# Experts of a mixture layer run in pairs on column halves of TensorE, with unsplit 32-bit weights

## What was changed

The weights of the experts are no longer split. They arrive in a ring of twelve slots of 1 MB, which lies over the old ring's buffers and three more megabytes that the attention part uses; half a slot (512 KB) holds weights of the pair's first expert, the other half those of its second. Tokens are gathered by expert: 64 slots for each, 256 slots at a time for four experts, in the high and the low part of the token values. The first expert of a pair uses output rows 0 to 63 (columns 0 to 63 of the array), the second 64 to 127, and their matmuls are plain 32-bit ones. Each pair's result is split in high and low and scattered into sums that stay in four PSUM banks through the whole stage. The branch for overflow now runs if an expert has over 64 tokens. The rest of the kernel still splits its weights.

```diff
+S_LAYER = [C_LAYER[0], C_LAYER[0] + C_MOE]
+NSPLIT = S_LAYER[1] + C_MOE
+def split_source(c):
+    return c if c < S_LAYER[1] else c + 3 * NE
+CAP = 64
+NPAIR = NE // 2
+NHALF = NPAIR // 2
+PARTS = 6
+LAYER_PARTS = NPAIR * PARTS
+SLOTS = 12
+SLOT_SHIFT = 9
+def slot_of(i):
+    return (i + SLOT_SHIFT) % SLOTS
+def expert_up(l, e):
+    return C_LAYER[l] + C_MOE + (3 * e - 1 if e else 0)
+def expert_down(l, e):
+    return C_LAYER[l] + C_MOE + (3 * e + 4 if e < NE - 1 else 3 * NE - 1)
+def part_source(l, i, half):
+    pair, j = i // PARTS, i % PARTS
+    e = 2 * pair + half
+    if j < 4:
+        return expert_up(l, e) + j // 2, j % 2 * (CH // 2)
+    return expert_down(l, e), (j - 4) * (CH // 2)
...
+        slot = [over(f"expert_part{i}", [P, CH], F32, (ring_at if i < 9 else ch_at - 9 * 4 * CH) + i * 4 * CH)
+                for i in range(SLOTS)]
+        tok_high = over("tok_high", [P, NT, D], F32R, v_at)
+        tok_low = over("tok_low", [P, NT, D], F32R, gh_at)
+        xg = [over(f"slots_x{i}", [P, KT, 4 * CAP], F32, xh_at + i * 4 * KT * 4 * CAP) for i in range(2)]
+        pick = over("pick", [P, 2, NT, 4 * CAP], F32R, probs_at)
+        spread = over("spread", [P, 2, NT, P], F32R, sm_at)
+        ys_high = over("pair_result_high", [P, D], F32R, rope_b_at)
+        ys_low = over("pair_result_low", [P, D], F32R, zm_at)
+        hidT = over("hid_turned", [P, 2, P], F32, c_tok_at)
+        turner = over("turner", [P, NT, P + 2 * NE], F32R, c_tok_at + 4 * 2 * P)
+        m_gate, m_hidden = gate[:, 0, :], conv[:, 0, :]
...
-            def load(c, u):
-                n = (WIDTH.get(c, CH) if isinstance(c, int) else CH) // 2
-                whole_c = stream[bass.ds(c, 1)].squeeze(0) if not isinstance(c, int) else stream[c]
+            def load(c):
+                u = c % RING
+                n = WIDTH.get(c, CH) // 2
+                if S_LAYER[1] <= c < S_LAYER[1] + RING:
+                    sync.wait_ge(part_used, LAYER_PARTS - SLOT_SHIFT + u + 1)
                 for part in range(2):
                     cols = slice(part * n, part * n + n)
                     sync.wait_ge(w_low, 2 * c - 2 * RING + part + 1)
-                    sync.dma_start(raw[:, u, cols], whole_c[:, cols]).then_inc(half_in[u][part], 16)
-            whole = NCHUNK // RING
+                    sync.dma_start(raw[:, u, cols], stream[split_source(c)][:, cols]).then_inc(half_in[u][part], 16)
+            def load_part(l, i):
+                at = slot_of(i)
+                if i >= SLOTS:
+                    sync.wait_ge(part_used, LAYER_PARTS * l + i - SLOTS + 1)
+                elif at >= 3 * RING:
+                    sync.wait_ge(s_done, 32 + 8 * (l + 1))
+                else:
+                    final = S_LAYER[l] + C_MOE - 1
+                    final -= (final - at) % RING
+                    if at < RING:
+                        sync.wait_ge(w_low, 2 * final + 2)
+                    else:
+                        sync.wait_ge(chunk_used, final + 1)
+                for half in range(2):
+                    c, lo = part_source(l, i, half)
+                    sync.dma_start(slot[at][:, half * CH // 2:(half + 1) * CH // 2], stream[c][:, lo:lo + CH // 2])\
+                        .then_inc(slot_in[at][half], 16)
             sync.wait_ge(w_low, 2)
-            for c in range(RING, 2 * RING):
-                load(c, c - RING)
-            with sync.Fori(2, whole) as i:
-                for u in range(RING):
-                    load(i * RING + u, u)
-            for c in range(whole * RING, NCHUNK):
-                load(c, c % RING)
+            for c in range(RING, S_LAYER[1]):
+                load(c)
+            for i in range(LAYER_PARTS):
+                load_part(0, i)
+            for c in range(S_LAYER[1], NSPLIT):
+                load(c)
+            for i in range(LAYER_PARTS):
+                load_part(1, i)
...
+                for p in range(NPAIR):
+                    half_group = p // 2 + 1
+                    act.wait_ge(part_used, LAYER_PARTS * l + PARTS * p + 4)
+                    if p0 + p:
+                        act.wait_ge(m_hid, p0 + p)
+                    nc.scalar.activation(m_gate, B[0][:, 0:DE], ACT.Silu).then_inc(m_silu, 1)
+                    if p + 1 < NPAIR:
+                        spread_copy(p + 1)
+                    act.wait_ge(m_tr, p0 + p + 1)
+                    nc.scalar.activation(hidT[:, :, :], B[0][:, 0:2 * P].rearrange("p (k s) -> p k s", k=2), ACT.Copy)\
+                        .then_inc(m_turned, 1)
+                    if half_group < NHALF:
+                        slots_even(half_group, 2 * (p % 2), B[1])
+                    act.wait_ge(part_used, LAYER_PARTS * l + PARTS * (p + 1))
+                    for half in range(2):
+                        nc.scalar.activation(ys_high[:, half * 512:(half + 1) * 512], B[2 + half][:, :], ACT.Copy)\
+                            .then_inc(ys_high_ready, 1)
...
+                link(tt(A3(19, EG), A3(10, EG), A3(17, EG), ALU.add))
+                tt(by_group(members), groups(5), inner(19), ALU.mult).then_inc(members_ready, 1)
+                token_low(1)
+                dve.wait_ge(members_ready, l + 1)
+                dve.wait_ge(place_done, l + 1)
+                link(stt(pos, B[1][:, 0:NT * NE], 1.0, members, ALU.add, ALU.mult))
+                picks(0)
...
+            def picks(half_group):
+                for t in range(NT):
+                    lo = t * NE + 4 * half_group
+                    ins = tt(pick[:, half_group % 2, t, :].rearrange("p (e j) -> p e j", e=4),
+                             cs("slot", 1, CAP + 1).unsqueeze(1).broadcast_to([P, 4, CAP]),
+                             pos[:, lo:lo + 4].unsqueeze(2).broadcast_to([P, 4, CAP]), ALU.is_equal)
+                ins.then_inc(pick_ready, 1)
...
+                for p in range(NPAIR):
+                    half_group = p // 2 + 1
+                    dve.wait_ge(m_silu, p0 + p + 1)
+                    dve.wait_ge(comb_ready, p0 + p + 1)
+                    stt(m_hidden, m_gate, comb[:, p:p + 1], B[0][:, DE:2 * DE], ALU.mult, ALU.mult).then_inc(m_hid, 1)
+                    if p + 1 < NPAIR:
+                        combined(p + 1)
+                    for half in range(2):
+                        dve.wait_ge(ys_high_ready, 2 * (p0 + p) + half + 1)
+                        cols = slice(half * 512, (half + 1) * 512)
+                        tt(ys_low[:, cols], B[2 + half][:, :], ys_high[:, cols].bitcast(F32), ALU.subtract).then_inc(ys_ready, 1)
+                    if half_group < NHALF:
+                        slots_odd(half_group, 2 * (p % 2) + 1, B[1])
+                    if p % 2 and (p + 3) // 2 < NHALF:
+                        picks((p + 3) // 2)
+                add()
...
-                def up(e, c, off, g, between=None):
-                    for j in range(2):
-                        s = (c + j) % RING
-                        low_half(c + j, 0, off)
-                        if e is None:
-                            pe.wait_ge(gx_low, 2 * g0 + j + 1)
-                        elif j == 0:
-                            pe.wait_ge(m_hid, e)
-                        for kk in range(4):
-                            k = 4 * j + kk
-                            if kk == 2:
-                                low_half(c + j, 1, off)
-                            x_of = slice((g % 2) * P, (g % 2 + 1) * P)
-                            ins = product(B[4][:, :], xh[:, k, x_of], xl[:, k, x_of],
-                                          wh[:, s, kk * 512:(kk + 1) * 512], wl[:, s, kk * 512:(kk + 1) * 512],
-                                          k == 0, k == KT - 1)
-                        ins.then_inc(chunk_used, 1)
-                        if j == 0 and between is not None:
-                            between()
...
+                def arrived(i, half):
+                    pe.wait_ge(slot_in[slot_of(i)][half], 16 * (LAYER_PARTS // SLOTS * l + i // SLOTS + 1))
+                def gather(half_group, j, o, sources):
+                    n = 4 * (l * NHALF + half_group) + j
+                    for kk in range(2):
+                        k = 2 * j + kk
+                        for src in sources:
                             for t in range(NT):
+                                ins = mm(o[:, kk * 4 * CAP:(kk + 1) * 4 * CAP], src[:, t, k * P:(k + 1) * P],
+                                         pick[:, half_group % 2, t, :], start=kk == 0 and t == 0 and src is tok_high,
+                                         stop=t == NT - 1 and src is tok_low, skip_group_check=True)
+                    return ins
+                def next_slots(half_group, j):
+                    n = 4 * (l * NHALF + half_group) + j
+                    pe.wait_ge(pick_ready, l * NHALF + half_group + 1)
+                    pe.wait_ge(x_even, (n + 1) // 2)
+                    pe.wait_ge(x_odd, n // 2)
```

(223 more changed lines are left out.)

304 lines of the change are left out of this document (106 added, 198 removed).

## The computation

```python
g = argmax(x @ w_group + b_group)                # one of 4 groups for each token
first, second = top2((x @ w_expert + b_expert)[experts of g])   # two of its 8 experts
for e in (first, second):
    h[token] += group_share * share[e] * ((silu(x @ w_gate[e]) * (x @ w_up[e])) @ w_down[e])
# w_gate[e], w_up[e]: 1024 x 256; w_down[e]: 256 x 1024; 3 MB for an expert, 96 MB for a layer
```

## Where the time went without the edit

| what | value |
|---|---|
| time, median of 3 runs | 1576.71 us (1571.78 to 1602.54) |
| the profiled execution: its span | 1572.8 us |
| TensorE busy (PE) | 1491.2 us, 95% |
| VectorE busy (DVE) | 1150.1 us, 73% |
| ScalarE busy (ACT) | 939.3 us, 60% |
| read from memory | 334.72 MB, 213 GB/s over the span |
| mean granted TensorE clock | 0.977 |
| weight split, VectorE part (L712) | 630 times, 742.2 us |
| weight split, ScalarE part (L358) | 630 times, 635.7 us |

### One profiled run, no edit

How to read it: one execution, slowest core, us unless ns; L and a number is a source line. 1 busy time by engine, 2 the same in 40 slices (tenths; PEclk the granted TensorE clock), 3 DMA queues, 4 the chain that set the end, 5 groups by cost and what they waited for, 6 DMA issues and landing times.

```text
span 1572.8 us, 24649 instructions
## 1 busy us (share of the span) xinstructions
PE 1491.2 (95%) x8036; PEld 1259.3 (80%) x8036; DVE 1150.1 (73%) x1885; ACT 939.3 (60%) x1522; POOL 32.5 (2%) x68
## 2 busy tenths in 40 slices
PE   7998999999999999989979999999899899999997
PEld 5877999988778999977768787878678778787875
DVE  6665666667676666665778898999666589898896
ACT  5354554454455544456457877777555367677774
POOL 0000000000010000010000000000000000000000
PEclk9999999999999999999999999999997899999998
DMA  8522655545414555541329999999521379998994
GB/s 327 168 79 81 202 174 184 191 159 176 145 50 151 176 188 191 181 158 60 130 86 327 363 312 352 317 363 343 206 94 50 111 258 350 313 361 314 347 345 184
DMA packets 92191, 336.84 MB, mean 214 GB/s; under 512 B 10512, under 2 KB 10640, under 8 KB 91984
## 3 DMA queue, kind: packets, MB, share of 16 engines
q1 hardware_dynamic: 92016, 335.51, 61.5%
q0 software_dynamic: 96, 0.30, 0.1%
HBM read 334.72 MB, written 1.05 MB: 213 GB/s over the span
## 4 chain that ended last, share of the span: by engine, by line
PE 85%; DVE 6%; ACT 4%; issue 2%; DMA 2%; POOL 1%; DVEq 0%; ACTq 0%; SPq 0%; POOLq 0%
PE bank L1248 24%; PE bank L1250 23%; PE bank L1249 23%; PE bank L1367 2%; PE bank L1477 2%; DVE w_low L712 2%; PE bank L1488 2%; PE bank L1375 1%; DMA raw<-stream 1%; ACT w_high L358 1%; PE bank L1300 1%; PE bank L1522 1%; PE bank L1311 1%; PE bank L1324 1%; ACT tok L368 1%
## 5 line engine op out<-in xcount | busy, mean ns | idle before, releaser
L712 DVE TENSOR_TENSOR w_low<-raw,w_high 128x1024 fp32r<-128x1024 f32 (+1 forms) x630 | 742.2, 1219 | 178.7 <-ACT w_high L358 176.3
L358 ACT ACTIVATE w_high<-raw 128x1024 fp32r<-128x1024 f32 (+1 forms) x630 | 635.7, 1051 | 109.0 <-PE bank L1250 70.0
L1248 PE MATMUL bank<-w_high,x_high 128*128 128x512 f32 (+1 forms) x928 | 375.7, 405 | 6.8 <-DVE rope_b L983 3.2
L1250 PE MATMUL bank<-w_high,x_low 128*128 128x512 f32 (+1 forms) x928 | 363.8, 392 | 0.0
L1249 PE MATMUL bank<-w_low,x_high 128*128 128x512 f32 (+1 forms) x928 | 361.7, 390 | 0.0
L1248 PEld LDWEIGHTS bank<-w_high,x_high 128*128 128x128 f32 x928 | 175.5, 189 | 45.4 <-issue 8.7
L1250 PEld LDWEIGHTS bank<-w_high,x_low 128*128 128x128 f32 x928 | 175.2, 189 | 38.3
L1248 PE MATMUL bank<-x_high,w_high 128*128 128x256 f32 (+1 forms) x712 | 201.8, 283 | 4.0 <-DVE x_low L731 3.8
L1249 PEld LDWEIGHTS bank<-w_low,x_high 128*128 128x128 f32 x928 | 175.9, 190 | 34.5 <-issue 1.4
L1250 PE MATMUL bank<-x_high,w_low 128*128 128x256 f32 (+1 forms) x712 | 201.3, 283 | 0.0
L1249 PE MATMUL bank<-x_low,w_high 128*128 128x256 f32 (+1 forms) x712 | 201.3, 283 | 0.0
(11 more groups left out here) (240 smaller groups left out, 1406.4 us busy)
## 6 DMA issues: line engine op xcount, KB each, us to landing
raw<-stream SPq DMA_DIRECT2D x628, 512.0 KB, 5.7
const_sb<-const SPq DMA_DIRECT2D x1, 2070.0 KB, 13.1
residual<-x SPq DMA_DIRECT2D x2, 512.0 KB, 4.0
final_gain<-fgain SPq DMA_DIRECT2D x2, 512.0 KB, 10.4
out<-residual SPq DMA_DIRECT2D x2, 512.0 KB, 2.6
small_sb<-small SPq DMA_DIRECT2D x1, 765.0 KB, 5.5
rope_a<-router POOLq DMA_DIRECT2D x2, 144.0 KB, 3.4
const_sb<-const SPq DMA_DIRECT2D x1, 136.0 KB, 4.3
```

What stands on the lines that cost most here:

```text
L358: nc.scalar.activation(wh[:, u, cols], raw[:, u, cols], ACT.Copy).then_inc(w_high, 1)
L712: tt(wl[:, u, cols], raw[:, u, cols], wh[:, u, cols].bitcast(F32), ALU.subtract).then_inc(w_low, 1)
L1248: mm(o, ah, bh, start=start, stop=False, **kw)
L1250: return mm(o, al, bh, start=False, stop=stop, **kw)
```

## Expected

TensorE was taken to bound the expert stages before, the weights after, at 280 us a layer; 35 us less for the first layer and 30 us for the second, 65 us in all, gave 1512 us, between 1478 and 1565 us.

## On the chip

The kernel now needs 6.1% less time.

The changed kernel takes 1476.52 us (median of four runs, 1470.64 to 1481.78). The ratio to the kernel before is 0.939, with a 95% interval of 0.9345 to 0.9436: about 6% faster. The ratio leaves out two slower executions of the kernel before, 1596.36 and 1602.54 us, beside its fast ones of 1571.78 and 1576.71 us. The profiled execution has a span of 1468.8 us against 1572.8 us, so the traces differ by 104.0 us.

What follows compares the result with a forecast made beforehand.

Steps and rivals of the forecast that it cites:

- TensorE is the bound before: Expert stage before: TensorE busy 286.5 of 287 us, tighter than the transfers at a DMA share of 0.94.
- The cost of a pair of experts: Expert stage after: 11.1 us of 32-bit products plus scatter, gather, spread and transposes, 15.6 us a pair, 250 us for 16.
- the weights then set the pace: Expert stage after: 100.7 MB of weights a layer at an estimated 360 GB/s take 280 us, more than TensorE's 250 us.
- the early start: Before each expert stage: weights start once the output projection leaves the ring, 12 MB ahead during routing, using the slow 30 us.
- The sum: Both layers: 35 us less for the first and, by an estimate, 30 us for the second, 65 us in all.
- longer route: Ahead of the expert stage: the longer route and the doubled gather, about 5 us, hide behind the weights.
- the start near 785 us: First layer: weight transfers can start near 785 us, when the output projection leaves the ring; last weights land near 1068 us.
- The strongest way to slower: Expert products: column halves do not overlap, 22.3 + 4.5 us a pair, near 1840 us; slower by over 2% had chance 0.16.

## Looking back

### Why the kernel became faster, and where the forecast was off

**The main cause of the measured 6% is that TensorE, which paces the expert stages before and after, has less to do for each pair of experts, and that holds only because the two experts of a pair run on the two column halves at the same time.** The products of a pair with its weights were 72 one-pass products of 512 columns before, one every 0.23 us, 16.6 us; now they are 24 32-bit products, which take 7.0 + 3.6 = 10.6 us. An expert stage took 306 and 308 us before and 253 us each after, which is the whole difference of the traces. With nothing changed but the order of the products in a pair, first all of one expert and then all of the other, the kernel took 1699.19 us, 222 us more than with the halves interleaved and 8% more than before the change. 32-bit products on half an array, taken alone, are a loss; two halves at once make them a gain.

**That TensorE is the bound before: right.** It was busy for 286.5 of 287 us there. The 437 us of VectorE and 358 us of ScalarE work that the change removes went by unseen, as the forecast said: TensorE's work is what the stage's time follows.

**The cost of a pair of experts, 15.6 us with overlapping halves, 250 us for the 16 pairs of a stage: right.** Two pairs take 31.89 us, so 15.94 us each, and the stage 253 us. The forecast counted 11.1 us for the 32-bit products, and they take 10.6 us; it counted no wait, and there are 1.51 us every second pair for the last gathered values from VectorE. In the products 32 records of 512 columns took 7.02 us, 0.22 us each, while one half alone, seen in the kernel that ran the experts' products one after the other, started a record every 0.43 us. The Trainium skill, "TensorEngine Tiling (Array Packing)", Overview, gives a theoretical factor of up to 2 for a dimension of at most 64; by these two paces the factor is 1.95, so the trace agrees.

**That the weights then set the pace, at 360 GB/s and 280 us a layer: wrong, and this is the step that failed.** The figure was worked out as 338 GB/s over a DMA share of 0.94. The stage after the change moved 394 GB/s, itself a demand (12.6 MB for two pairs in 31.9 us), and with the low halves of the gather and the scatter left out 409 GB/s at a share of 1.03. With all of one expert's products ahead of the other's the DMA engines moved 280 GB/s at a share of 0.79, and 280 / 0.79 = 354 would again have promised a limit that 409 disproves: the share of busy time does not fall in proportion when transfers are asked for less often. The 338 GB/s of before were what TensorE asked for, not what memory could give. The direct test is that leaving a quarter of the bytes unmoved changed nothing: 1477.26 us against 1476.52 us. What sets the pace after the change is TensorE's chain of 15.94 us a pair, 253 us a stage. The Trainium skill, "HBM Reference", Specifications (TRN2), has about 358 GB/s as a core's share with both cores of a pair streaming and about 425 GB/s for a core alone; here one core runs, and the 409 GB/s lie on the side of the second figure. An estimate by the 425 GB/s of the Trainium skill would have been 237 us for 100.7 MB, below TensorE's 250 us.

**That much of the gain comes from the early start, with 12 MB ahead: wrong in size.** The transfers do start early and move 406 GB/s during the routing. But a ring of half the size took 1481.19 us, 5 us more, and its expert stage took the same 253 us. As the weights can flow faster than TensorE uses them, a head start buys little.

**The sum.** The forecast took 35 us off the first stage's end and 30 us off the second. With the stage at TensorE's own 253 us, from a first product 4.9 us later, it is 48 us at the end of the first stage and 56 us from there to the end. The 4.9 us of longer route, which the forecast let hide behind the weights, were paid in full. That the forecast came this close is in part luck: its two misses on the weights ran against each other. At 280 us a layer they were 27 us slower than the stage turned out, and the start near 785 us, 29 us ahead of the measured first product, took about as much off again.

**The strongest way to slower, the halves not overlapping, at 1840 us: the right danger, and not met.** Of what was tried it was the one thing that turned the sign: the kernel that takes most of the overlap away stands at 1699 us. Part of the overlap remains in that kernel: its `up` product takes 12.26 us, where 32 records at 0.43 us would be 13.8 us. With the overlap gone at both switches of a pair as well, 3.1 us a pair, the time would be near 1797 us by an estimate from these figures, not far from the 1840 us.

What stays open: how fast the stage would be if TensorE did not wait. Leaving the low parts out of the gather and the scatter took 3.7 us of products out of every two pairs and gave back 1.4 us on average, since waits for VectorE and ScalarE took their place and the granted clock fell to 0.81 in the product behind ten of fourteen of the longest waits (8.78 us in place of 7.09 us). A kernel in which those waits are gone was not tried.

### What to carry to other kernels

When small outputs leave half of the array's columns empty, put two independent products on the two halves and let them alternate in the instruction stream: the same instructions in blocks cost 222 us here. A DMA rate measured while another engine paces the stage is a demand, not a limit, and here dividing it by the DMA share did not make it one. The highest rate in any stretch is only a lower bound of the limit: of the windows of 10 us in the first expert stage before, the best moved 384 GB/s, more than 360, but still less than the 409 GB/s seen later. And when work is removed from the pacing engine, look at what it waits for next, since of 60 us of TensorE work that was taken out here 16 us came off the time.

### What the runs showed of the hardware that was not expected

At the switch from one column half to the other, more than one record overlaps: 32 records in two blocks of 16 took 12.26 us and 16 records in two blocks of 8 took 5.35 us. At the 0.43 us of a single half these would be 13.8 and 6.9 us, so each switch saves about 1.5 us, the time of three to four records, at both lengths of the blocks. A second surprise is the clock: behind waits of 1.51 us every 32 us the `up` product of the changed kernel took 7.09 us all fourteen times, and where the low parts were left out, with waits of 1.99 us and two more of 0.31 us in between, it took 8.7 to 8.8 us ten times out of fourteen, at a granted clock of 0.81 in the windows read.
